# Input projection of a two-layer hybrid backbone: the order of GpSimd's work within a step

## The edit

Within a step GpSimd now issues the row-adding transfers of tile i-2 first, then the gathers of tile i+2 (layer 1 only), and then waits for the mean of tile i+1 and takes its root. The waits of each part stay with it, and what follows in the step is unchanged.

```diff
                 def step(i):
-                    if FUSE and i + 2 < NT:
-                        gather(i + 2)
-                    if i + 1 < NT:
-                        pool.wait_ge(mean_done, i + 2)
-                        pool.tensor_tensor(small[:, 3:4], small[:, 1:2], minus_half[:, 0:1], ALU.pow).then_inc(root_done, 1)
                     j = i - 2
                     if is_tile(j):
                         last = j in (CT - 1, NT - 1)
...
                                            ).then_inc(next_in, 16)
                         after = ins["k_zero"] if last else po[(j + 1) % 3][0:1, :]
                         pool.dma_start(pf[j % 2][P - 1:P, :], after, accum_op=ALU.add).then_inc(next_in, 16)
+                    if FUSE and i + 2 < NT:
+                        gather(i + 2)
+                    if i + 1 < NT:
+                        pool.wait_ge(mean_done, i + 2)
+                        pool.tensor_tensor(small[:, 3:4], small[:, 1:2], minus_half[:, 0:1], ALU.pow).then_inc(root_done, 1)
                     j = i - 3
                     if is_tile(j):
                         pool.wait_ge(kd_done, j + 1)
```

## What the kernel has to compute

```python
def rms_norm(x, gain, eps=NORM_EPS):
    y = xf * lax.rsqrt(jnp.mean(xf * xf, axis=-1, keepdims=True) + eps)
    return (y * gain.astype(jnp.float32)).astype(x.dtype)

def ada_norm(x, gain, shift, scale):
    return rms_norm(x, gain) * (1 + scale) + shift

p_l = ada_norm(x, g_mix[i], sh1, sc1) @ w_in[i]
...
def rwkv_inputs(p, mu, w0, w2, a0, a2, g2, k_k, k_a):
    prev = jnp.pad(p[:, :-1], ((0, 0), (1, 0), (0, 0)))
    nxt = jnp.pad(p[:, 1:], ((0, 0), (0, 1), (0, 0)))
    pf = (p + mu * (0.5 * (prev + nxt) - p)).astype(jnp.float32)
    r, k, v, wd, ad, gd = jnp.split(pf, [o1, o2, o3, o4, o5], axis=-1)
    ...
```

## The kernel as it stood

| | |
|---|---|
| median of three runs | 4811.72 us |
| span of the profiled execution | 4811.6 us |
| TensorE matmul busy | 4062.3 us (84%) |
| VectorE busy | 2163.3 us (45%) |
| GpSimd busy | 506.6 us (11%) |
| layer 0, 80 to 480 us: TensorE / VectorE / GpSimd busy of 400 us | 349.86 / 195.88 / 106.53 us |
| layer 1, 2450 to 2860 us: the same, of 410 us | 317.95 / 225.30 / 117.88 us |
| granted TensorE clock in the two stretches | 0.92 and 0.88 |

### Its profile

How to read it: one execution, slowest core, us unless ns; L and a number is a source line. 1 busy time by engine, 2 the same in 40 slices (tenths; PEclk the granted TensorE clock), 3 DMA queues, 4 the chain that set the end, 5 groups by cost and what they waited for, 6 DMA issues and landing times. The chain is left out here.

```text
span 4811.6 us, 90001 instructions
## 1 busy us (share of the span) xinstructions
PE 4062.3 (84%) x38594; PEld 2401.7 (50%) x38594; DVE 2163.3 (45%) x2888; ACT 1196.1 (25%) x1971; POOL 506.6 (11%) x522
## 2 busy tenths in 40 slices
PE   4998979978999795999959879799689979588893
PEld 1443545648888453444424444366588864333341
DVE  1465437755666543111116654477466656301014
ACT  0221126742322110001002211377223322000001
POOL 0232310001000100000003323100000000000001
PEclk7999969989999897999979999899899989799996
DMA  8467441014332765998976674400322223598996
GB/s 333 138 171 208 135 121 30 23 59 134 103 100 85 263 250 215 400 406 355 395 311 187 196 215 135 122 25 18 102 82 65 65 87 144 231 387 359 394 427 235
DMA packets 250854, 927.52 MB, mean 193 GB/s; under 512 B 36916, under 2 KB 100340, under 8 KB 221824
## 3 DMA queue, kind: packets, MB, share of 16 engines
q1 hardware_dynamic: 204312, 751.07, 42.1%
q0 software_dynamic: 28704, 117.20, 8.5%
q10 hardware_dynamic: 17480, 53.95, 2.8%
HBM read 717.07 MB, written 165.77 MB: 183 GB/s over the span
## 5 line engine op out<-in xcount | busy, mean ns | idle before, releaser
L855 PE MATMUL ps<-w,hT 128*128 128x480 f32 (+3 forms) x2240 | 889.1, 557 | 1.4 <-ACT hT L641 1.4
L2693 PE MATMUL ps<-w,xT 128*32 128x512 f32 (+2 forms) x3104 | 674.1, 618 | 69.1 <-DMA w<-in_e_w 64.1
L855 PEld LDWEIGHTS ps<-w,hT 128*128 128x128 f32 x2240 | 436.4, 199 | 433.2 <-issue 409.9
L2636 DVE TENSOR_TENSOR sg<-sg,ps 128x512 f32<-128x512 f32 x46 | 31.6, 688 | 981.0 <-ACT sg L2424 981.0
L2693 PEld LDWEIGHTS ps<-w,xT 128*32 128x32 f32 (+2 forms) x3104 | 240.0, 138 | 464.6 <-issue 451.5
L1167 DVE TENSOR_REDUCE nm<-ps 128x1 f32<-128x1280 f32 (+1 forms) x216 | 295.9, 1370 | 139.7 <-PE ps L1258 139.7
L2693 PE MATMUL ps<-w,hT 128*32 128x512 f32 (+2 forms) x1552 | 324.9, 594 | 3.5 <-ACT hT L2415 3.5
L1258 PE MATMUL ps<-KT,qs 32*128 32x512 f32 (+3 forms) x1200 | 283.7, 590 | 49.1 <-DMA ident<-in_k_ident 23.3
L1125 ACT ACTIVATE work<-ps,nm 128x1280 f32<-128x1280 f32 (+1 forms) x216 | 265.9, 1231 | 97.1 <-DVE nm L1167 92.9
L2169 PE MATMUL ps<-w_out,yT 128*128 128x512 f32 x576 | 256.0, 603 | 14.6 <-ACT yT L2009 14.6
L619 ACT ACTIVATE po<-ps 128x480 f32<-128x480 f32 (+3 forms) x140 | 75.2, 540 | 661.3 <-PE ps L855 656.7
(11 more groups left out here) (332 smaller groups left out, 5330.6 us busy)
## 6 DMA issues: line engine op xcount, KB each, us to landing
w<-in_e_w SPq DMA_DIRECT2D x192, 2048.0 KB, 20.2
wt<-in_w_mod SPq DMA_DIRECT2D x8, 3072.0 KB, 24.7
w_mod<-in_w_mod POOLq DMA_DIRECT2D x3, 8192.0 KB, 30.3
s_ye<-yo ACTq DMA_DIRECT2D x46, 512.0 KB, 10.7
w<-in_w_in SPq DMA_DIRECT2D x12, 1920.0 KB, 15.7
ra<-s_scan SPq DMA_DIRECT2D x160, 128.0 KB, 2.8
kb<-s_scan SPq DMA_DIRECT2D x160, 128.0 KB, 2.9
s_ye<-zero POOLq DMA_DIRECT2D x68, 256.0 KB, 3.4
```

The costliest lines, as they stand in the source:

```text
L855: mm = pe.matmul(ps[:, c, a - c0:b - c0], hT[i % 2][:, t, :], w[:, c, t, a - c0:b - c0], start=(t == 0), stop=(t == DT - 1))
L2693: mm = pe.matmul(ps[lo:hi, bank, :], xs[:, t, lo:hi], w[p % 3][:, t, cols], start=(t == 0), stop=(t == nt - 1), skip_group_check=len(tiles ...
```

## Forecast, written ahead of the run

TensorE, stopping each steady step for VectorE's mixing and its row-adding transfers, bounds the input projection; about 6 x 3.6 + 6 x 4.5 us, near 48 us, less a little for overlap, gives 4765 us, range 4745 to 4788.

## Measured

The changed kernel takes 4761.1 us (median of four runs, 4760.44 to 4768.4) against 4812.93 us on the same chip before: a ratio of 0.99, 95% interval 0.9888 to 0.9912. The profiled executions have spans of 4758.6 us after and 4811.6 us before. TensorE's matmul time fell from 4062.3 to 4037.3 us with the same 38594 matmuls, so part of the gain is that the same products ran faster.

What follows compares the result with a forecast made beforehand.

Steps and rivals of the forecast that it cites:

- TensorE's stop for the mixed low-rank columns, with the slower products behind it, is the price of a step: Steady steps: in one of layer 0 TensorE waits 2.63 us, and 16 products behind take about 1.6 us more.
- The sum: Seven steps of each layer hold both parts; about 6 x 3.6 + 6 x 4.5 us, near 48 us, won.
- The stop goes: Layer 0's row-adding transfers land near 268 us, just behind the normalization; TensorE's stop and the slower products go.
- VectorE's loop through the load of x is the next bound: Then bounds steps: about 31 us, not 34.9, in layer 0; 33 to 34, not 38, in layer 1.
- The transfers start when the projected tile is there: Row-adding transfers can leave at the tile's last copy: about 3.7 us earlier in layer 0, 6.8 in layer 1.
- The root is not late: Three issues take some 2.6 us, ending about when the mean arrives; VectorE takes the root only 4 us later.
- The way to a slower kernel: Rival: earlier transfers hold root and gathers, crowd x's load; each step grows 1 to 2 us, 4830 us; slower 0.04.

## Afterwards

### Why the prediction was right, and where its terms were off

**The main cause.** The time fell by 52 us (4812.93 to 4761.1) because three transfers that add the next row to each tile now leave GpSimd before it blocks on the mean of another tile (both layers) and on the sum of x that its gathers need (layer 1). VectorE's mixing had waited for them in every step, and behind it TensorE in nearly all. Put behind the mean's wait again, the transfers gave back nearly everything (4809.75 us against 4814.23, 0.999), though in layer 1 a late root had a share in that; put behind the gathers alone, they gave back layer 1's gain and kept layer 0's (4785.2 us against 4814.23, 0.9946). Neither part of the move would do for both layers.

**TensorE's stop for the mixed low-rank columns, with the slower products behind it, is the price of a step: right.** Both terms account for nearly all that the steady steps won. TensorE turns the mixed low-rank columns once a step and waits for them. Over six steady steps these stops fell from 15.7 to 4.2 us in layer 0 and from 27.3 to 6.8 us in layer 1. The 16 products behind a stop take 6.61 us at the higher of TensorE's two clock levels (so they did throughout the run whose layer 0 had no stops, at a granted clock of 1.00); what they took beyond that fell from 7.2 to 1.3 us in layer 0 and from 9.1 to 1.2 us in layer 1. The forecast took 1.6 us a step for this, from the 8.30 us of one step of layer 0; over the six steps it was nearer 1 us a step there. The granted clock of layer 0 from 171 to 376 us rose from 0.95 to 0.99 of 2.4 GHz.

**The sum: near, in part by luck.** The forecast was 4765 us (4745 to 4788), some 47 us less than before; 52 us were won. The six steady steps shrank by 17.9 us in layer 0 and 26.3 us in layer 1, where 21.6 and 27 had been put down. The other 9 us of the 53 between the two profiled spans lie outside these steps and were in no term of the sum: about 4 us in the last steps of layer 0 and 2.5 us in those of layer 1, and 2.2 us ahead of the first transfer that moved, where the change does nothing and the runs differ by some 3 us (tile 3's rows were turned at 168.4 to 171.7 us in the four kernels after, at 170.7 us before). So what the steady steps fell short of was made up by terms that nobody had forecast.

**The stop goes: only in part.** The forecast had TensorE's stop gone. In one step of layer 0 it fell from 2.6 us to 1.7 us, in one of layer 1 from 5.6 to 1.7 us. The rest is hardly a wait for transfers any more. VectorE's first mixing instruction on the low columns took 0.56 us when GpSimd was quiet, and 1.62 us in most steps now that it runs beside one of GpSimd's products:

```profile
256.20 0.56 DVE L724 SCALAR_TENSOR_TENSOR pf<-pf,po 128x384 f32<-128x384 f32 x1 [1.00 <-DMA pf<-po]
```

That row is from a run in which SyncE also loads x earlier; there the mixing starts as the product ends (254.19 to 256.32 us), and in the next step, started 0.18 us after the product's end, it took 0.56 us again. With the change alone the product ran from 258.17 to 260.30 us and the mixing from 259.10 to 260.73. The Trainium skill says of this, in "SBUF — State Buffer", section "Who interferes with whom", that a VectorE instruction with two inputs in SBUF contends with a GpSimd instruction that reads SBUF, and calls the port pair that the two engines share an exclusive lock. The trace agrees: the mixing ended 0.43 us after the product, a little less than its own length of 0.56.

In layer 1 a smaller stop is new: TensorE waited about 1 us for the normalized rows in three of the steps.

**VectorE's loop through the load of x is the next bound: right in layer 0, half in layer 1.** The forecast put the step at about 31 us in layer 0 and 33 to 34 in layer 1; measured from mean to mean, the steady steps are 32.0 us and 33.3 us. The 1 us missed in layer 0 is about the 1.06 us by which the mixing grew: a step of 35.0 us before, less its wait of 4.1 us for the transfers, is 30.9 us, and 1.06 us more is 31.9. That is a sum from the two traces; no run took the growth away alone. When SyncE issued the load of x ahead of its stores and shifted copies, steps of layer 0 fell to 29.94 us, TensorE's own length, so there the loop did go through x. In layer 1 the six steps then fell only from 192.7 to 190.0 us, and VectorE waited 1.3 to 2.3 us for the row-adding transfers, and in half of the steps 1.5 us or more for the root: other loops were nearly as long there, and the forecast had seen one.

**The transfers start when the projected tile is there: off by a wait.** The forecast let them leave with the tile's last copy, 3.7 us earlier in layer 0 and 6.8 us in layer 1 (6.9 us by the two times it gives). After the change, in one step of layer 0, the last copy of the tile ended at 246.17 us and the transfers left at 248.54 us, held by SyncE's shifted copies into the same rows. GpSimd waited for those copies in all six steady steps of layer 0. It cost nothing there, since the mixing then started with no wait.

**The root is not late: right in the steady steps.** The forecast counted on slack for the root that GpSimd now takes last. It follows the mean by 0.25 us in one step of layer 0 and by 1.65 us in one of layer 1, and VectorE takes it some 4.5 us after the mean. Only in the first step with transfers did VectorE wait for it, 2.57 us in layer 0 and 5.15 us in layer 1 (0.65 and 0.68 us before), and TensorE did not stop for that. The run that put both transfers and gathers between mean and root shows where the slack ends: at 6.2 us VectorE waited 2.31 us.

**The way to a slower kernel**, transfers that hold root and gathers and crowd the load of x, was there in its parts but not in its price: the gathers' landing went from 4.9 and 6.1 us to 10.4 and 12.9 us, and in one step of layer 1 the wait for x stayed at 4.28 us, after 4.23.

### What to carry to other kernels

On an engine that issues transfers in order, look at each one's earliest possible start (when its data is there) beside the time at which the engine gets to it: a wait for something else in front of it is part of its latency, and a consumer two engines on may be paying it every step. Work whose consumer has slack goes last, but read how much slack: a root that was taken 4.5 us after the mean could be late by that and no more. When a wait of this kind goes, the next loop can be close (here a step fell by 3 to 5 us and no further), so size the gain by that loop's length, with the slower instructions that new overlaps bring.

### What had not been expected of the hardware

The last of the three row-adding transfers carries a single row of 7.5 KB and lands later after its issue than the 840 KB one in front of it: 10.3 us against 7.9 us in layer 1 before, 10.7 against 7.8 after. As it is issued last and lands last, it closes the wait.

VectorE's normalization slows down in the same way in both kernels: its second instruction took 1.22 us in the first steps and 2.12 us from the step on in which a GpSimd product or sum runs beside it.
